# The transposes of a job's activations set behind the next job's tokens, and the gather indices set ahead of the job table, in a one-core kernel with routed experts

## The chip, the cores and the metric

The kernel runs on one core of one Trainium2 chip. Its time is the device time of one execution in microseconds, and a figure for a kernel is the median of several executions. A profiled execution is a further one, with a time of its own and a trace of every engine.

## What is computed

One decoder layer over 512 tokens of 1024 channels in float32: a token mixer (a gated recurrence and a convolution, merged and projected), then a mixture of 16 expert networks of which each token takes two, then a norm. The change lies in the mixture alone:

```python
def _moe(h, w_router, router_bias, w_gate, w_up, w_down):
    ...
    w = w / jnp.sum(w, axis=-1, keepdims=True)
    ...
    for e in range(N_EXPERTS):
        a = jax.nn.silu(hf @ w_gate[e]) * (hf @ w_up[e])
        y = y + comb[:, e:e + 1] * (a @ w_down[e])
```

## The kernel before

**Jobs.** The kernel routes the tokens on the chip. The two choices of each token are sorted by expert and cut into jobs of 64 tokens of one expert. In the profiled execution there are 24 jobs. Jobs are worked in rounds of three lanes (`LANES`), each lane with weight buffers of its own (`ew`, six chunks of 1 MB). The 64 rows of a job use half of TensorE's width, so every product is split into two halves over the columns (`GT` = 2).

**One job on TensorE (PE).** `gate(j)` is 32 matmuls (L874) into one bank of the PSUM tile `proj`, `up(j)` 32 more into its other bank, `tokens(j+1)` the four 128x128 transposes (L864) of the next job's rows `xg`, `act_t` the two 128x128 transposes (L896) of an activation tile `a_t` into a bank of the PSUM tile `ha`, and `down` 16 matmuls (L910) into another bank of `ha`. In the kernel before, PE works lane by lane in the order gate(j), act_t(j-1), up(j), tokens(j+1), down(j-1). The first three lanes are written out, the rest is a loop of rounds.

**The other engines.** ScalarE (ACT) takes silu of the gate's bank (L1134) and copies the transposed tokens to `heT` (L1140), which gate(j+1) waits for. VectorE (DVE) does, per job, `product` (L1713: `a_t` = silu times up), `act_out` (L1719: the transposed activations copied from `ha` to `aT`) and `y_out` (L1724: the result of down, times a row of gains, into `y_sb`). GpSimd (POOL) gathers the rows of the job after the next by index (L1831, an indirect DMA, 25 in all) and scatters the result (L1842). SyncE (SP) loads the weights of the next rounds, chunk by chunk, as gate, up and down report themselves done.

**Waits that the change touches.** `act_t(j)` waits for `s_a` (product j done) and `s_at` (the copy before done). `down(j)` waits for `s_at` (the copy j done), and for `s_y` (result j-1 out of its bank). `product(j)` waits for the silu, for `s_up`, and for `s_ad` (the transposes of job j-1 done, so that `a_t` may be written). As there was one buffer `aT`, the copy j-1 also waited for `s_dn` (down j-2 done).

**Ahead of the loop.** DVE works out a few tables from the routing. PE multiplies two one-hot matrices (L853) into a table of token indices, and reports it by `s_ix`. From it DVE makes `idx_s` and `idx_g` (L1696 to L1702), the latter reported by `s_ig`, for which the first indexed gather on POOL waits (that of job 1: job 0's rows are gathered by a matmul). The job table `jobs_i` (up to L1680, reported by `s_jb`) says which expert each position has. SP reads it before its first refill, and ACT waits for it before its first silu. `wsel` (up to L1693) holds the two weights of each token and is used at the very end. Small DVE steps there go through the helper `tt_`, whose line is L1527.

Of the kernel before, what the change touches and what calls it, by code (L numbers as in the profile page):

```python
# [33 lines left out]
P = 128  # L34
# [59 lines left out]
def trunk_kernel(nc, xT, x, cols, consts, masks, w_ada, b_ada_row, w_in, w_o_hgrn, w_o_conv,  # L94
# [15 lines left out]
    with ctx:  # L110
# [10 lines left out]
        def at(name, where, shape, dt=F32, plus=0):  # L121
            return nc.alloc_sbuf_tensor_at(name, shape, dt, offset=placed[where] + plus)
# [88 lines left out]
        aT = at("aT", "K", [P, 4 // GT, P])  # L211
# [357 lines left out]
        def _(pe):  # L569
# [329 lines left out]
            def down(j, r, s, first=False):  # L899
                pe.wait_ge(s_at, j + 1)  # L900
                if not first:
                    pe.wait_ge(s_y, j)
                for c in (4, 5):
                    pe.wait_ge(s_er[s][c], r * 16 + (32 if s == 2 else 16))
                    w = expert_view(s, c)
                    for k in range(2):
                        fb = 2 * (c - 4) + k
                        i_, c_ = fb // (4 // GT), fb % (4 // GT)
                        for i in range(GT):
                            mm = pe.matmul(ha[JS * i:JS * i + JS, 1, 0:DG_], aT[:, c_, JS * i_:JS * i_ + JS],  # L910
                                           w[:, k, DG_ * i:DG_ * i + DG_], start=(fb == 0), stop=(fb == 3))
                mm.then_inc(s_dn, 1)

            def lane(j, r, s, back, first=False, second=False):
                gate(j, r, s, first)
                if not first:
                    act_t(j - 1, second)
                up(j, r, s, first)
                tokens(j + 1)
                if not first:  # L920
                    down(j - 1, back, (s - 1) % LANES, second)
# [9 lines left out]
            act_t(last * LANES + (LANES - 1))  # L931
# [238 lines left out]
        def _(dve):  # L1170
# [343 lines left out]
            def settle():  # L1514
                dve.wait_ge(s_r, n_r[0])
# [20 lines left out]
            for tt in range(TT):  # L1536
# [133 lines left out]
            settle()  # L1670
            by_lane = lambda ap: ap.rearrange("p (s r) -> p s r", s=LANES)
# [22 lines left out]
            dve.wait_ge(s_ix, 1)  # L1694
            table = pp[:, 704:704 + NPOS]
            go(dve.tensor_scalar(rt[:, 10, 0:NPOS], table, 0.0, float(PADIDX), ALU.is_equal, ALU.mult))  # L1696
            go(dve.scalar_tensor_tensor(rt[:, 11, 0:NPOS], table, float(GT), part[:, 0:1].broadcast_to([P, NPOS]),
                                        ALU.mult, ALU.add))
            settle()
            tt_(idx_s[:, :], rt[:, 10, 0:NPOS], rt[:, 11, 0:NPOS], ALU.add)  # L1700
            settle()
            dve.tensor_single_scalar(idx_g[:, :], idx_s[:, :], GT * T - 1, ALU.bitwise_and).then_inc(s_ig, 1)  # L1702
# [12 lines left out]
            def act_out(j, first=False):  # L1715
                dve.wait_ge(s_ad, j + 1)
                if not first:
                    dve.wait_ge(s_dn, j)
                dve.tensor_copy(aT[:, :, :].rearrange("p c n -> p (c n)"), ha[:, 0, 0:FG]).then_inc(s_at, 1)  # L1719
# [6 lines left out]
            def lane(j, first=False, second=False):  # L1726
                if not first:
                    act_out(j - 1, second)
                product(j, first)
                if not first:  # L1730
                    y_out(j - 1)

            for s in range(LANES):
                lane(s, s == 0, s == 1)
            last = last_round(dve)
            with dve.Fori(1, last + 1) as rr:
                for s in range(LANES):
                    lane(rr * LANES + s)
            act_out(last * LANES + (LANES - 1))
# [177 lines left out]
```

## Time and profile before

| | us |
|---|---|
| time, median of three runs | 876.65 |
| lowest and highest | 876.29, 877.86 |
| the profiled execution | 877.76 |
| its span in the trace | 875.9 |
| PE busy | 818.2 (93%) |
| DVE busy | 474.8 (54%) |
| ACT busy | 202.0 (23%) |
| POOL busy | 142.8 (16%) |

The profiled execution is 1.11 us above the median, and 1.9 us of it lie outside the span. The expert loop runs from about 566 to 848 us of the span. In the rows below PE is a matmul and PEld the load of its stationary operand. SPq is SP's queue. Lines of one form that follow each other are merged, so a row's length runs from the start of the first to the end of the last. A matmul's end is modelled, its start is recorded.

### The profile page before, as it was taken

How to read it: one execution, taken by the hardware profiler on the slowest of the kernel's cores; microseconds unless marked ns; L12 is line 12 of the kernel's file. 1: busy time of each engine (PE TensorE's matmuls, PEld its weight loads, DVE VectorE, ACT ScalarE, POOL GpSimd, SP SyncE). 2: the span in 40 equal slices, each digit the busy share in tenths (PEclk: the TensorE clock that was granted, in tenths of full speed). 3: DMA queues.
4: the chain of work that ended last, by engine and by line, in shares of the span. 5: the costliest groups of instructions: out<-in, count | busy, mean ns of one | idle time of the engine just before them, and what ended most of it. 6: DMA issues, size and time to landing. Idle time of an engine off the chain costs nothing.

```text
span 875.9 us, 14246 instructions
## 1 busy us (share of the span) xinstructions
PE 818.2 (93%) x5766; PEld 599.1 (68%) x5766; DVE 474.8 (54%) x637; ACT 202.0 (23%) x261; POOL 142.8 (16%) x200
## 2 busy tenths in 40 slices
PE   2899999999999999999999999889999999999960
PEld 0578889889799878787888899655555555555530
DVE  3649996987698965878777655701111111111117
ACT  3441211122422134622222342200000000000012
POOL 0000321321323200410000000022222222222220
PEclk9999998999999999999999999999999999999995
DMA  9923231212121121258775758998999999998316
GB/s 316 369 75 97 96 97 49 98 49 96 49 97 50 54 93 49 98 192 281 247 240 192 263 194 337 400 381 333 337 394 396 399 391 400 395 395 308 134 35 278
DMA packets 102207, 191.59 MB, mean 219 GB/s; under 512 B 4151, under 2 KB 41287, under 8 KB 102161
## 3 DMA queue, kind: packets, MB, share of 16 engines
q1 hardware_dynamic: 89042, 160.79, 50.6%
q10 hardware_dynamic: 9168, 19.40, 6.6%
q0 software_dynamic: 3952, 10.76, 3.4%
q8 instruction: 33, 0.54, 0.3%
q14 instruction: 12, 0.10, 0.0%
HBM read 182.54 MB, written 10.49 MB: 220 GB/s over the span
## 4 chain that ended last, share of the span: by engine, by line
PE 84%; DVE 6%; DMA 3%; SPq 3%; issue 2%; ACT 1%; POOL 0%; ACTq 0%; DVEq 0%; POOLq 0%
PE proj L874 19%; PE proj L572 15%; PE proj L574 14%; PE proj L573 14%; PE ha L910 10%; PE pp L678 2%; SPq L476 2%; DMA ada_w<-in_w_ada 2%; PE pp L864 2%; PE ha L896 1%; SPq L479 1%; PE pp L656 1%; PE ha L708 1%; PE pp L733 1%; PE ha L745 1%
## 5 line engine op out<-in xcount | busy, mean ns | idle before, releaser
L874 PE MATMUL proj<-ew,heT 128*64 128x256 f32 x1536 | 175.0, 381 | 0.7 <-ACT heT L1140 0.7
L874 PEld LDWEIGHTS proj<-ew,heT 128*64 128x64 f32 x1536 | 108.7, 137 | 65.4 <-issue 16.4
L572 PE MATMUL proj<-h_hi,w_hi 128*128 128x512 f32 x368 | 146.2, 397 | 3.8 <-DVE h_lo L1242 3.2
L574 PE MATMUL proj<-h_hi,w_lo 128*128 128x512 f32 x368 | 143.4, 390 | 0.0
L573 PE MATMUL proj<-h_lo,w_hi 128*128 128x512 f32 x368 | 143.3, 389 | 0.0
L1364 DVE SCALAR_TENSOR_TENSOR acc<-u_t,cols_t,acc 128x512 f32<-128x512 f32 x120 | 91.1, 808 | 0.6
L1201 DVE TENSOR_TENSOR w_lo<-w_raw,w_hi 128x2048 fp32r<-128x2048 f32 x35 | 80.2, 2291 | 15.8 <-ACT w_hi L957 15.8
L910 PE MATMUL ha<-ew,aT 128*64 128x512 f32 x384 | 87.7, 598 | 0.9 <-DVE aT L1719 0.9
L957 ACT ACTIVATE w_hi<-w_raw 128x2048 fp32r<-128x2048 f32 x36 | 68.7, 1909 | 69.6 <-PE proj L574 44.9
L572 PEld LDWEIGHTS proj<-h_hi,w_hi 128*128 128x128 f32 x368 | 69.1, 188 | 22.5 <-issue 8.4
L574 PEld LDWEIGHTS proj<-h_hi,w_lo 128*128 128x128 f32 x368 | 69.1, 188 | 14.6
L573 PEld LDWEIGHTS proj<-h_lo,w_hi 128*128 128x128 f32 x368 | 69.1, 188 | 14.2 <-issue 0.5
L1724 DVE TENSOR_TENSOR y_sb<-ha,rows 128x512 f32<-128x512 f32 x24 | 16.6, 692 | 90.5 <-PE ha L910 90.5
L1827 POOL COPY gi<-idx_g 128x1 int32 (+1 forms) x25 | 4.7, 188 | 325.0 <-DVE idx_g L1702 191.8
L910 PEld LDWEIGHTS ha<-ew,aT 128*64 128x64 f32 x384 | 25.5, 136 | 46.1 <-issue 45.8
L1713 DVE TENSOR_TENSOR a_t<-proj,sg_t 128x256 f32<-128x256 f32 x24 | 10.2, 424 | 78.2 <-PE proj L874 78.2
L1719 DVE COPY aT<-ha 128x256 f32<-128x256 f32 x24 | 10.2, 424 | 73.8 <-PE ha L896 73.8
L1469 DVE SCALAR_TENSOR_TENSOR ada_acc<-ada_p,cact,ada_acc 128x512 f32<-128x512 f32 x64 | 47.9, 751 | 3.0 <-DMA ada_p<-in_w_ada 1.2
L1134 ACT ACTIVATE sg_t<-proj 128x256 f32<-128x256 f32 x24 | 9.2, 385 | 150.4 <-PE proj L874 150.4
L572 PE MATMUL proj<-w_hi,h_hi 128*128 128x256 f32 x128 | 38.6, 302 | 0.0
L1140 ACT ACTIVATE heT<-pp 128x512 f32<-128x512 f32 x25 | 14.9, 597 | 101.9 <-PE pp L864 101.9
L573 PE MATMUL proj<-w_lo,h_hi 128*128 128x256 f32 x128 | 37.7, 295 | 0.0
(254 smaller groups left out, 1237.3 us busy)
## 6 DMA issues: line engine op xcount, KB each, us to landing
ew<-in_w_gate SPq DMA_DIRECT2D x32, 1024.0 KB, 15.2
ew<-in_w_up SPq DMA_DIRECT2D x32, 1024.0 KB, 15.2
ew<-in_w_down SPq DMA_DIRECT2D x32, 1024.0 KB, 14.5
w_raw<-in_w_in SPq DMA_DIRECT2D x28, 1024.0 KB, 5.1
ada_p<-in_w_ada ACTq DMA_DIRECT2D x16, 1024.0 KB, 5.2
ada_w<-in_w_ada SPq DMA_DIRECT2D x8, 1024.0 KB, 13.7
w_raw<-in_w_o_hgrn SPq DMA_DIRECT2D x4, 1024.0 KB, 5.5
w_raw<-in_w_out SPq DMA_DIRECT2D x4, 1024.0 KB, 10.0
```

Source lines behind the costliest of these rows:

```text
L476: sp.dma_start(ada_w[i][:, :, :], wa[:, 4 * h:4 * h + 4, c0:c0 + T]).then_inc(s_ada[i], 16)
L572: pe.matmul(outap, a_hi, b_hi, start=first, stop=False)
L573: pe.matmul(outap, a_hi, b_lo, start=False, stop=False)
L574: return pe.matmul(outap, a_lo, b_hi, start=False, stop=last)
L678: mm = pe.matmul(pp[64 * j:64 * j + keys, 32 * u:32 * u + 32], k_t[:, h, t0:t0 + keys], tblk(q_t[:, h, t0:t0 + 64], m, 1), start=True, sto ...
L864: mm = pe.transpose(pp[:, P * c:P * c + P], xg[:, P * c:P * c + P], ident)
L874: mm = pe.matmul(out_ps[JS * i:JS * i + JS, 0:FG], heT[:, c_, JS * j_:JS * j_ + JS], w[:, k, FG * i:FG * i + FG], start=(kb == 0), stop=(k ...
L910: mm = pe.matmul(ha[JS * i:JS * i + JS, 1, 0:DG_], aT[:, c_, JS * i_:JS * i_ + JS], w[:, k, DG_ * i:DG_ * i + DG_], start=(fb == 0), stop= ...
L957: act.activation(w_hi[:, n % 2, :], w_raw[:, n % 2, :], ACT.Copy).then_inc(s_hi, 1)
L1201: dve.tensor_tensor(w_lo[:, n % 2, :], w_raw[:, n % 2, :], w_hi[:, n % 2, :].bitcast(F32), ALU.subtract).then_inc(s_lo, 1)
L1364: dve.scalar_tensor_tensor(acc[:, ct, :], src, tap, acc[:, ct, :], ALU.mult, ALU.add).then_inc(s_cv, 1)
L1469: dve.scalar_tensor_tensor(dst, ada_p[g % 2][:, k, :], cact[:, kk:kk + 1], dst, ALU.mult, ALU.add).then_inc(s_aa, 1)
```

## The change

There are three edits.

1. On PE and on DVE the transposes and the copy of job j move from the next lane into job j's own: PE's order becomes gate(j), up(j), tokens(j+1), act_t(j), down(j-1), and DVE's becomes product(j), act_out(j), y_out(j-1), where it was act_out(j-1), product(j), y_out(j-1).
2. `aT` becomes three buffers, one per lane, and the copy no longer waits for `s_dn`.
3. Ahead of the loop, DVE waits for `s_ix` and makes the gather indices first, then the job table and the token weights.

```diff
--- before.py
+++ after.py
@@ -208,7 +208,7 @@
         heT = at("heT", "F", [P, KT // GT, P], F32, 4096)
         sg_t = at("sg_t", "F", [P, FG], F32, 6144)
         a_t = at("a_t", "F", [P, FG], F32, 7168)
-        aT = at("aT", "K", [P, 4 // GT, P])
+        aT = [at(f"aT{s}", "K", [P, 4 // GT, P], F32, 4 * P * (4 // GT) * s) for s in range(LANES)]
         gfin = at("gfin", "TMP", [P, D])
         fin = [at("fin0", "HT", [P, 2, D]), at("fin1", "HT", [P, 2, D], F32, 8192),
                at("fin2", "HT", [P, 2, D], F32, 16384), at("fin3", "HT", [P, 2, D], F32, 24576)]
@@ -907,16 +907,15 @@
                         fb = 2 * (c - 4) + k
                         i_, c_ = fb // (4 // GT), fb % (4 // GT)
                         for i in range(GT):
-                            mm = pe.matmul(ha[JS * i:JS * i + JS, 1, 0:DG_], aT[:, c_, JS * i_:JS * i_ + JS],
+                            mm = pe.matmul(ha[JS * i:JS * i + JS, 1, 0:DG_], aT[s][:, c_, JS * i_:JS * i_ + JS],
                                            w[:, k, DG_ * i:DG_ * i + DG_], start=(fb == 0), stop=(fb == 3))
                 mm.then_inc(s_dn, 1)
 
             def lane(j, r, s, back, first=False, second=False):
                 gate(j, r, s, first)
-                if not first:
-                    act_t(j - 1, second)
                 up(j, r, s, first)
                 tokens(j + 1)
+                act_t(j, first)
                 if not first:
                     down(j - 1, back, (s - 1) % LANES, second)
 
@@ -928,7 +927,6 @@
             with pe.Fori(1, last + 1) as r:
                 for s in range(LANES):
                     lane(r * LANES + s, r, s, r if s else r - 1)
-            act_t(last * LANES + (LANES - 1))
             down(last * LANES + (LANES - 1), last, LANES - 1)
 
 
@@ -1668,29 +1666,6 @@
             settle()
             go(dve.tensor_reduce(rt[:, 12, 0:NPOS], ge, AX.X, ALU.add))
             settle()
-            by_lane = lambda ap: ap.rearrange("p (s r) -> p s r", s=LANES)
-            tt_(by_lane(kept)[:, :, 1:MAXR], by_lane(rt[:, 12, 0:NPOS])[:, :, 1:MAXR], by_lane(rt[:, 12, 0:NPOS])[:, :, 0:MAXR - 1],
-                ALU.is_equal)
-            settle()
-            go(dve.scalar_tensor_tensor(kept, kept, float(KEPT), rt[:, 12, 0:NPOS], ALU.mult, ALU.add))
-            settle()
-            go(dve.tensor_scalar(jobs_i[:, 0:NPOS], kept, -1.0, None, ALU.add))
-            go(dve.tensor_scalar(jobs_i[:, NPOS:NPOS + 1], n_rounds, -1.0, None, ALU.add))
-            settle()
-            dve.memset(nst[:, 1:2], 0.0).then_inc(s_jb, 1)
-
-
-            tt_(rt[:, 15:17, :], twice(r(0)), rt[:, 13:15, :], ALU.mult)
-            settle()
-            go(dve.tensor_reduce(wsel[:, :, :].rearrange("p a b -> p (a b)"),
-                                 rt[:, 15:17, :].rearrange("p c (a e) -> p (c a) e", e=NE), AX.X, ALU.add))
-            settle()
-            tt_(r(18, 16, 20), wsel[:, 0, :], wsel[:, 1, :], ALU.add)
-            settle()
-            go(dve.reciprocal(r(18, 20, 24), r(18, 16, 20)))
-            settle()
-            tt_(wsel[:, 0, :], wsel[:, 0, :], r(18, 20, 24), ALU.mult)
-            tt_(wsel[:, 1, :], wsel[:, 1, :], r(18, 20, 24), ALU.mult)
             dve.wait_ge(s_ix, 1)
             table = pp[:, 704:704 + NPOS]
             go(dve.tensor_scalar(rt[:, 10, 0:NPOS], table, 0.0, float(PADIDX), ALU.is_equal, ALU.mult))
@@ -1700,6 +1675,29 @@
             tt_(idx_s[:, :], rt[:, 10, 0:NPOS], rt[:, 11, 0:NPOS], ALU.add)
             settle()
             dve.tensor_single_scalar(idx_g[:, :], idx_s[:, :], GT * T - 1, ALU.bitwise_and).then_inc(s_ig, 1)
+            by_lane = lambda ap: ap.rearrange("p (s r) -> p s r", s=LANES)
+            tt_(by_lane(kept)[:, :, 1:MAXR], by_lane(rt[:, 12, 0:NPOS])[:, :, 1:MAXR], by_lane(rt[:, 12, 0:NPOS])[:, :, 0:MAXR - 1],
+                ALU.is_equal)
+            settle()
+            go(dve.scalar_tensor_tensor(kept, kept, float(KEPT), rt[:, 12, 0:NPOS], ALU.mult, ALU.add))
+            settle()
+            go(dve.tensor_scalar(jobs_i[:, 0:NPOS], kept, -1.0, None, ALU.add))
+            go(dve.tensor_scalar(jobs_i[:, NPOS:NPOS + 1], n_rounds, -1.0, None, ALU.add))
+            settle()
+            dve.memset(nst[:, 1:2], 0.0).then_inc(s_jb, 1)
+
+
+            tt_(rt[:, 15:17, :], twice(r(0)), rt[:, 13:15, :], ALU.mult)
+            settle()
+            go(dve.tensor_reduce(wsel[:, :, :].rearrange("p a b -> p (a b)"),
+                                 rt[:, 15:17, :].rearrange("p c (a e) -> p (c a) e", e=NE), AX.X, ALU.add))
+            settle()
+            tt_(r(18, 16, 20), wsel[:, 0, :], wsel[:, 1, :], ALU.add)
+            settle()
+            go(dve.reciprocal(r(18, 20, 24), r(18, 16, 20)))
+            settle()
+            tt_(wsel[:, 0, :], wsel[:, 0, :], r(18, 20, 24), ALU.mult)
+            tt_(wsel[:, 1, :], wsel[:, 1, :], r(18, 20, 24), ALU.mult)
             for i in range(1, GT):
                 tk = slice(JS * i, JS * i + JS)
                 go(dve.tensor_copy(rows[tk, 3, 0:DG_], rows[tk, 3, DG_ * i:DG_ * i + DG_]))
@@ -1712,31 +1710,27 @@
                     dve.wait_ge(s_ad, j)
                 dve.tensor_tensor(a_t[:, :], proj[:, 1, 0:FG], sg_t[:, :], ALU.mult).then_inc(s_a, 1)
 
-            def act_out(j, first=False):
+            def act_out(j, s):
                 dve.wait_ge(s_ad, j + 1)
-                if not first:
-                    dve.wait_ge(s_dn, j)
-                dve.tensor_copy(aT[:, :, :].rearrange("p c n -> p (c n)"), ha[:, 0, 0:FG]).then_inc(s_at, 1)
+                dve.tensor_copy(aT[s][:, :, :].rearrange("p c n -> p (c n)"), ha[:, 0, 0:FG]).then_inc(s_at, 1)
 
             def y_out(j):
                 dve.wait_ge(s_dn, j + 1)
                 dve.wait_ge(s_ys, j * 16 + 16)
                 dve.tensor_tensor(y_sb[:, :], ha[:, 1, 0:DG_], rows[:, 3, 0:DG_], ALU.mult).then_inc(s_y, 1)
 
-            def lane(j, first=False, second=False):
-                if not first:
-                    act_out(j - 1, second)
+            def lane(j, s, first=False):
                 product(j, first)
+                act_out(j, s)
                 if not first:
                     y_out(j - 1)
 
             for s in range(LANES):
-                lane(s, s == 0, s == 1)
+                lane(s, s, s == 0)
             last = last_round(dve)
             with dve.Fori(1, last + 1) as rr:
                 for s in range(LANES):
-                    lane(rr * LANES + s)
-            act_out(last * LANES + (LANES - 1))
+                    lane(rr * LANES + s, s)
             y_out(last * LANES + (LANES - 1))
```

PE in the loop of rounds, second lane. L896 is act_t, L864 tokens, L910 down, L874 gate (`ew_0`, `ew_1`) and up (`ew_2`, `ew_3`). A piece of the difference:

```order
 L874 MATMUL proj<-ew_0_137,heT 64x256 x8
 L874 MATMUL proj<-ew_1_138,heT 64x256 x8
-L896 MATMUL ha<-con_t,a_t 128x128 x2
 L874 MATMUL proj<-ew_2_139,heT 64x256 x8
 L874 MATMUL proj<-ew_3_140,heT 64x256 x8
 L861 REGISTER_ALU
 L864 MATMUL pp<-con_t,xg 128x128 x4
-L910 MATMUL ha<-ew_4_135,aT 64x512 x4
-L910 MATMUL ha<-ew_5_136,aT 64x512 x4
+L896 MATMUL ha<-con_t,a_t 128x128 x2
+L910 MATMUL ha<-ew_4_135,aT_154 64x512 x4
+L910 MATMUL ha<-ew_5_136,aT_154 64x512 x4
```

The two transposes leave the place between gate and up and stand between tokens and down, and down reads a buffer of its lane.

DVE in the same lane, with the semaphores that each instruction waits for (`act_transposed` is `s_ad`, `down_done` is `s_dn`). Before:

```order
L1719 COPY aT<-ha 128x256 [waits down_done,act_transposed]
L1709 REGISTER_ALU
L1713 TENSOR_TENSOR a_t<-proj,sg_t 128x256 [waits act_transposed,up_done,silu_done]
L1723 ISA [waits down_done]
L1724 TENSOR_TENSOR y_sb<-ha,rows 128x512 [waits y_scattered]
```

After, where L1711 is the product, L1715 the copy and L1720 y_out:

```order
L1707 REGISTER_ALU
L1711 TENSOR_TENSOR a_t<-proj,sg_t 128x256 [waits act_transposed,up_done,silu_done]
L1715 COPY aT_155<-ha 128x256 [waits act_transposed]
L1719 ISA [waits down_done]
L1720 TENSOR_TENSOR y_sb<-ha,rows 128x512 [waits y_scattered]
```

The copy comes behind the product and waits for the transposes alone.

DVE ahead of the loop. Before, L1677 to L1680 end the job table, L1685 to L1690 and the L1527 rows around them are the token weights, L1696 to L1702 the indices:

```order
L1677 TENSOR_SCALAR jobs_i<-rt 128x33
L1678 TENSOR_SCALAR jobs_i<-rt 128x1
L1680 MEMSET nst 128x1
L1527 TENSOR_TENSOR rt<-rt 128x128
L1685 TENSOR_REDUCE wsel<-rt 128x8
L1527 TENSOR_TENSOR rt<-wsel 128x4
L1690 RECIPROCAL rt<-rt 128x4
L1527 TENSOR_TENSOR wsel<-wsel,rt 128x4 x2
L1696 TENSOR_SCALAR rt<-pp 128x33
L1697 SCALAR_TENSOR_TENSOR rt<-pp,part 128x33
L1527 TENSOR_TENSOR idx_s<-rt 128x33
L1702 TENSOR_SCALAR idx_g<-idx_s 128x33
```

After, L1667 is what was L1669, L1671 to L1677 are the indices, L1682 to L1687 the job table:

```order
L1667 TENSOR_REDUCE rt<-rt 128x33
L1671 TENSOR_SCALAR rt<-pp 128x33
L1672 SCALAR_TENSOR_TENSOR rt<-pp,part 128x33
L1525 TENSOR_TENSOR idx_s<-rt 128x33
L1677 TENSOR_SCALAR idx_g<-idx_s 128x33
L1525 TENSOR_TENSOR rt<-rt 128x3x10
L1682 SCALAR_TENSOR_TENSOR rt<-rt 128x33
L1684 TENSOR_SCALAR jobs_i<-rt 128x33
L1685 TENSOR_SCALAR jobs_i<-rt 128x1
L1687 MEMSET nst 128x1
```

The four steps of the indices come ahead of five steps of the job table and six of the weights. Nothing of SP, ACT or POOL is moved.

## Rows read from the trace of the kernel before

**Rows 1.** The page: shares of the last chain, by engine.
```profile
PE 84%; DVE 6%; DMA 3%; SPq 3%; issue 2%; ACT 1%; POOL 0%; ACTq 0%; DVEq 0%; POOLq 0%
```

**Rows 2.** Windows, expert loop: start:end, length, busy (count) per engine, PEclk, DMA share, GB/s.
```profile
606.00:820.00 214.00, 214.00 (x1582) 113.36 (x1579) 28.14 (x55) 18.27 (x37) 51.97 (x112) 1.00 0.97 367
```

**Rows 3.** The page's groups: busy us, mean ns, idle just before, releaser.
```profile
L910 PE MATMUL ha<-ew,aT 128*64 128x512 f32 x384 | 87.7, 598 | 0.9 <-DVE aT L1719 0.9
...
L1713 DVE TENSOR_TENSOR a_t<-proj,sg_t 128x256 f32<-128x256 f32 x24 | 10.2, 424 | 78.2 <-PE proj L874 78.2
```

**Rows 4.** Timeline, third job, start us, length us, engine, line, [idle<-releaser].
```profile
591.25 0.20 PEld L896 LDWEIGHTS ha<-con_t,a_t 128*128 128x128 f32 x2 [0.39 <-issue]
...
591.62 3.67 PE L874 MATMUL proj<-ew,heT 128*64 128x256 f32 x32
...
595.22 0.42 PEld L864 LDWEIGHTS pp<-con_t,xg 128*128 128x128 f32 x4 [0.39 <-issue]
...
595.40 0.42 DVE L1713 TENSOR_TENSOR a_t<-proj,sg_t 128x256 f32<-128x256 f32 x1 [3.25 <-PE proj L874]
595.81 0.20 PEld L910 LDWEIGHTS ha<-ew,aT 128*64 128x64 f32 x4 [0.17 <-issue]
...
595.92 0.60 ACT L1140 ACTIVATE heT<-pp 128x512 f32<-128x512 f32 x1 [4.17 <-PE pp L864]
```

**Rows 5.** The same timeline where the expert loop begins.
```profile
565.05 1.13 PE L853 MATMUL pp<-job,slot 128*64 128x33 f32 x32 [0.60 <-DVE job L1662]
565.56 0.70 DVE L1669 TENSOR_REDUCE rt<-rt 128x33 f32<-128x528 f32 x1
...
567.06 0.06 DVE L1680 MEMSET nst<- 128x1 f32 x1
...
568.24 0.19 DVE L1696 TENSOR_SCALAR rt<-pp 128x33 f32<-128x33 f32 x1
...
568.79 0.18 DVE L1702 TENSOR_SCALAR idx_g<-idx_s 128x33 int32<-128x33 int32 x1
...
570.08 1.06 POOL L1831 DMA_INDIRECT xg<-h_rows,gi  x1 [0.33 <-issue]
571.44 0.97 SPq L457 DMA_DIRECT2D ew<-in_w_gate  x2
...
574.71 0.66 PE L864 MATMUL pp<-con_t,xg 128*128 128x128 f32 x4 [1.60 <-DMA xg<-h_rows,gi]
575.40 0.60 ACT L1140 ACTIVATE heT<-pp 128x512 f32<-128x512 f32 x1 [5.26 <-PE pp L864]
...
576.05 3.67 PE L874 MATMUL proj<-ew,heT 128*64 128x256 f32 x32 [0.69 <-ACT heT L1140]
...
583.62 0.42 PEld L864 LDWEIGHTS pp<-con_t,xg 128*128 128x128 f32 x4 [0.38 <-issue]
...
584.15 0.42 DVE L1713 TENSOR_TENSOR a_t<-proj,sg_t 128x256 f32<-128x256 f32 x1 [3.60 <-PE proj L874]
```

**Rows 6.** One line of the program, the gather L1831: landing of its 25 DMAs.
```profile
DMA to landing us min/median/max: 3.2/6.2/7.3
```

**Rows 7.** Windows of 1 us around the first gather, columns as in Rows 2.
```profile
572.00:573.00 1.00, 1.00 (x11) 0.52 (x7) 0.00 (x0) 0.00 (x0) 0.00 (x0) 1.00 0.97 338
573.00:574.00 1.00, 0.11 (x2) 0.00 (x0) 0.42 (x1) 0.00 (x0) 0.00 (x0) 1.00 0.96 236
```

**Rows 8.** Timeline where the expert loop ends, all engines.
```profile
838.82 0.42 PEld L864 LDWEIGHTS pp<-con_t,xg 128*128 128x128 f32 x4 [0.39 <-issue]
...
839.41 0.20 PEld L910 LDWEIGHTS ha<-ew,aT 128*64 128x64 f32 x4 [0.17 <-issue]
...
843.21 0.69 DVE L1724 TENSOR_TENSOR y_sb<-ha,rows 128x512 f32<-128x512 f32 x1 [3.79 <-PE ha L910]
843.81 0.41 DVE L1719 COPY aT<-ha 128x256 f32<-128x256 f32 x1
...
844.35 0.20 PEld L910 LDWEIGHTS ha<-ew,aT 128*64 128x64 f32 x4 [1.16 <-issue]
```

More of the change, by code:

```diff
@@ L1670, in _ @@
             settle()
+            dve.wait_ge(s_ix, 1)
+            table = pp[:, 704:704 + NPOS]
+            go(dve.tensor_scalar(rt[:, 10, 0:NPOS], table, 0.0, float(PADIDX), ALU.is_equal, ALU.mult))
+            go(dve.scalar_tensor_tensor(rt[:, 11, 0:NPOS], table, float(GT), part[:, 0:1].broadcast_to([P, NPOS]),
+                                        ALU.mult, ALU.add))
+            settle()
+            tt_(idx_s[:, :], rt[:, 10, 0:NPOS], rt[:, 11, 0:NPOS], ALU.add)
+            settle()
+            dve.tensor_single_scalar(idx_g[:, :], idx_s[:, :], GT * T - 1, ALU.bitwise_and).then_inc(s_ig, 1)
             by_lane = lambda ap: ap.rearrange("p (s r) -> p s r", s=LANES)
@@ L1693, in _ @@
             tt_(wsel[:, 1, :], wsel[:, 1, :], r(18, 20, 24), ALU.mult)
[L1694 to L1698, printed above, removed]
-            settle()
-            tt_(idx_s[:, :], rt[:, 10, 0:NPOS], rt[:, 11, 0:NPOS], ALU.add)
-            settle()
-            dve.tensor_single_scalar(idx_g[:, :], idx_s[:, :], GT * T - 1, ALU.bitwise_and).then_inc(s_ig, 1)
             for i in range(1, GT):
```

## The prediction

> **What bounds the kernel now.** I read four views in this order. The chain that ended last comes first: PE has 84% of it [rows 1]. Then the windows of the expert loop, since every edit acts there or just ahead of it: from 606 to 820 us PE is busy for 214.00 of 214.00 us at a granted clock of 1.00, while DVE is busy for 28 us [rows 2]. So one more wait on PE is paid in full unless it is shorter than what PE has queued, and work taken off DVE is worth nothing. DMA's busy share is 0.97 beside it, so the weights come little faster than they are used. Third, the groups: down (L910) sat idle 0.9 us in all, released by the copy to `aT`, which happened once, at the end of the loop; within the loop the present order hides every hand-over [rows 3]. Last, the timeline of a job, which shows how much cover each hand-over has [rows 4], of the loop's start [rows 5] and of its end [rows 8].
>
> **Edit 1, inside the loop.** Let T be the start of tokens(j+1) on PE. Before, act_t(j) came a down and a gate later, some 7 us behind its product. Now only four transposes lie between up(j) and act_t(j). In the third job T is 595.22, DVE's product starts at 595.40 and PE's next work, the first load of down, starts at 595.81 [rows 4]. So the cover is 0.59 us. The product starts at T + 0.18 and takes 0.424 [rows 3], so it ends at T + 0.60. The hand-over from DVE to PE is read at the loop's end: the copy ends at 843.81 + 0.41 = 844.22 and PE's load starts at 844.35, which is 0.13 [rows 8]. act_t can start at T + 0.60 + 0.13 = T + 0.73, where PE would have been free at T + 0.59. The new wait is 0.14 us. Its bounds: a hand-over from ACT to PE took 0.05 (the copy to `heT` ends at 575.40 + 0.60 = 576.00, gate starts at 576.05 [rows 5]), which would leave 0.06; and the load of the first operand, if it had been hidden, would come on top, at most 0.20 for the two loads together [rows 4], which would make 0.34. I take 0.14, since the row for DVE is the same pair of engines, and since the cold start costs nothing in the nearest rows: from the start of tokens to ACT's copy it is 0.69 us behind a wait (574.71 to 575.40 [rows 5]) and 0.70 without one (595.22 to 595.92 [rows 4]).
>
> Of 24 jobs, job 0 and job 23 are treated apart, which leaves 22: 22 x 0.14 = **+3.1 us**. Behind the waiting transposes stand down(j-1) and gate(j+1) on PE, so all of it is paid. What the move takes out of the place between gate and up, 0.37 us a job (591.25 to the up at 591.62 [rows 4]), comes back between tokens and down: no gain. On DVE the copy now stands between product(j) and y_out(j-1). It is ready some 0.5 us after act_t starts, y_out must wait for down in any case, and down takes 3.8 us to reach it (839.41 to 843.21 [rows 8]): nothing. The removed wait for `s_dn` and the third of the buffers free nothing either, as the copy waited for the transposes last. On ACT `heT` is copied at the same distance from T as before, with act_t and down to cover it. POOL's gathers follow T and have a whole job of 11.6 us for at most 7.3 us of landing [rows 6].
>
> In job 1 the product started 0.53 behind T, not 0.18 (583.62 to 584.15 [rows 5]). The row names no cause. If that comes again, act_t(1) waits 0.35 longer: **+0.35**, which I take in.
>
> **Edit 3, ahead of the loop.** PE waited 1.60 us for the first indexed gather before tokens(1), which started at 574.71 [rows 5]. The indices ran from 568.24 to 568.79 + 0.18 = 568.97, 0.73 us. They now follow L1669, which ends at 566.26. Their table is there by then: PE's row ends at 565.05 + 1.13 = 566.18 and DVE sees such an end some 0.1 later, so the moved wait for `s_ix` costs DVE 0 to 0.1. The indices are ready at 566.29 + 0.73 = 567.02, 1.95 us sooner, and the gather issues at 568.13 instead of 570.08. When it lands is the open term. It took 4.6 us (570.08 to 574.7), in a stretch in which the traffic fell from full to 338 and 236 GB/s [rows 7]; the median of all 25 is 6.2, the longest 7.3 [rows 6]. With 4.6 it lands at 572.7, before PE comes to tokens(1) at 574.71 - 1.60 = 573.11: 1.60 gained. With 6.2 it lands at 574.3: 0.4 gained. With 7.3 it would be 575.4, a loss of 0.7, but traffic thins out from 572 on in either case. I take a landing at 573.8, between the first two: **-0.9**.
>
> Behind the wait for tokens(1) stands gate(1), 1.34 us later, since it waits for `heT` (576.05 - 574.71). act_t(0), which stood after gate(1), now falls into that gap: PE's up(0) ended at 573.11, so product(0), which starts about 0.15 later and takes 0.42, is done before 573.8. Its 0.37 us leave the path: **-0.37**.
>
> The job table is ready at 567.12 + 0.73 = 567.85. SP's first refill came 4.3 us behind it, at 571.44 [rows 5], and would come at 572.2. It loads for the next round, which begins 28 us later (599.3, two jobs of 11.6 after 576.05), so nothing waits for it, and ACT's first silu also waits for gate(0), whose 32 matmuls end one up of about 3.6 us ahead of 573.11, at 569.5, later than the table. The wait for `s_ix` also holds the weights of the tokens, used after the loop.
>
> The Trainium skill's page "SBUF — State Buffer", section "SBUF: two separate sides", speaks against this edit: while DVE copies float32 from SBUF to SBUF, GpSimd can't write the descriptors of its DMA. The moved gather issues beside DVE's copy L1705 and the weights, where before DVE was idle; by that rule it would be held to about 0.3 us more and the sum would be 0.3 higher. No row of the kernel before has the two side by side.
>
> **The end.** Before, down(23) started at 844.35, T + 5.53 with T = 838.82, waiting for the copy. Now act_t(23) is at T + 0.73, down(22) 0.37 later at T + 1.10, its result is taken out from T + 4.90 (3.80 later) for 0.69 us, and down(23), which needs that bank, starts 0.13 later at T + 5.72. The copy's wait of 0.9 is gone, and y_out's takes its place: **+0.2**.
>
> **Sum:** 3.1 + 0.35 - 0.9 - 0.37 + 0.2 = **+2.4 us**. The profiled execution, 877.76, becomes 880.2. It stood 1.1 above the median, so the median becomes 876.65 + 2.4 = **879.1 us**.
>
> **Rivals.**
> A, the wait also exposes an operand load. Then each of 22 jobs pays about 0.15 more (half to all of the 0.20), the sum is 5.7 and the time 882.4. Against it stand the equal 0.69 and 0.70 above. 
> B, faster: the product is ready in time. If PE's release from DVE, or the product itself, came 0.14 sooner than my rows, the loop would cost nothing, and with the gather fully hidden the time is 876.65 - 1.60 - 0.37 + 0.2 = 874.9. The place is the seam behind tokens; with the gather's full gain it is faster from a wait of under 0.08 on (22 x 0.08 = 1.8). The row of 0.13 is against it, ACT's 0.05 for it.
> C, the weight stream is the true bound and swallows PE's waits: DMA share 0.97 [rows 2]. Then only the start counts, 876.65 - 1.3 + 0.2 = 875.6. Against it: PE was never idle in those 214 us.
> D, the indices come late, because the table on PE ends later than I read or the gather lands no sooner. The sum is then 3.1 + 0.35 + 0.2 - 0.37 = 3.3 and the time 880.0.
>
> **How the numbers follow.** The forecast has 0.68, A 0.11, B 0.07, C 0.06, D 0.08. The forecast's own spread is a wait of 0.10 to 0.20 a job (2.2 to 4.4) and the start's -0.7 to -2.0, which gives 877.1 to about 881; the range goes on toward A, to 881.8. A difference of 0.2%, 1.75 us, is what a measurement can tell here, so "slower" begins at 878.4 and "faster" ends at 874.9. Of the forecast 0.46 lies above 878.4 and 0.22 within; A and D are slower (0.19); B is split 0.05 faster, 0.02 same; C is 0.01 faster, 0.05 same. Slower 0.65, same 0.29, faster 0.06.
>
> **What the profile after would show.** L896 has an idle of about 0.14 before it in each job, released by the product, and the jobs follow each other at 11.74 instead of 11.60 us. The gather issues at about 568.1, the idle before tokens(1) falls from 1.60 to about 0.7, and L896 appears once between tokens(1) and gate(1). The last down waits for y_out, not for the copy. PEclk stays 1.00 through the loop. I am wrong if the distance between jobs grows by less than 0.08 or more than 0.25 us, or if the gather lands later than before.

## The result, and the profile after

The changed kernel takes 875.02 us (median of 20 runs), the kernel before 876.61 us beside it, 1.6 us more. The ratio is worked out from the fast runs alone (one run of the kernel before, of 1412.26 us, was slow) and not from the two medians; it is 0.9964, with a 95% interval of 0.995 to 0.9978: faster by 0.2 to 0.5%. A slowdown of 2.4 us was forecast. The profiled execution took 874.57 us, with a span of 872.7.

The page of the changed kernel, the chain by engine and the group of down:

```profile
PE 82%; DVE 7%; DMA 5%; SPq 3%; issue 2%; ACT 2%; POOL 0%; ACTq 0%; DVEq 0%; POOLq 0%
...
L910 PE MATMUL ha<-ew,aT 128*64 128x512 f32 x384 | 87.9, 599 | 1.0 <-DVE y_sb L1720 1.0
```

The wait of down that the group names is now for y_out, which takes the result before out of its bank (1.0 us, at the end), where it was for the copy [rows 3]. Next, the timeline of the third job, the answer to [rows 4]:

```profile
593.11 0.42 PEld L864 LDWEIGHTS pp<-con_t,xg 128*128 128x128 f32 x4 [0.38 <-issue]
593.12 0.66 PE L864 MATMUL pp<-con_t,xg 128*128 128x128 f32 x4
593.29 0.42 DVE L1711 TENSOR_TENSOR a_t<-proj,sg_t 128x256 f32<-128x256 f32 x1 [6.27 <-PE proj L874]
593.76 0.20 PEld L896 LDWEIGHTS ha<-con_t,a_t 128*128 128x128 f32 x2 [0.23 <-DVE a_t L1711]
...
594.14 0.20 PEld L910 LDWEIGHTS ha<-ew,aT 128*64 128x64 f32 x4 [0.17 <-issue]
...
597.20 0.14 PEld L874 LDWEIGHTS proj<-ew,heT 128*64 128x64 f32 x2 [0.29 <-issue]
597.62 7.08 PE L874 MATMUL proj<-ew,heT 128*64 128x256 f32 x64
...
604.63 0.42 PEld L864 LDWEIGHTS pp<-con_t,xg 128*128 128x128 f32 x4 [0.38 <-issue]
...
605.28 0.20 PEld L896 LDWEIGHTS ha<-con_t,a_t 128*128 128x128 f32 x2 [0.23 <-DVE a_t L1711]
```

The wait is there: L896 is released by the product, 0.65 us behind the start of tokens. But from one tokens to the next are 604.63 - 593.11 = 11.52 us, where the kernel before had 11.60. Gate and up now run as one piece. The chain of waits shows that piece, for the kernel before:

```profile
587.86 3.45 PE proj L874 x32
591.32 0.37 PE ha L896 x2
591.69 3.60 PE proj L874 x32
595.29 0.59 PE pp L864 x4
```

and for the changed one:

```profile
597.79 6.91 PE proj L874 x64
604.70 0.59 PE pp L864 x4
```

With the transposes in the middle gate and up took 3.45 + 0.37 + 3.60 = 7.42 us, now 6.91: 0.51 less, though the two transposes take 0.37 there. The start and the end of the loop, the answers to [rows 5] and [rows 8]:

```profile
563.75 1.12 PE L853 MATMUL pp<-job,slot 128*64 128x33 f32 x32 [0.60 <-DVE job L1660]
...
566.85 1.06 POOL L1825 DMA_INDIRECT xg<-h_rows,gi  x1 [0.41 <-issue]
...
573.20 0.66 PE L864 MATMUL pp<-con_t,xg 128*128 128x128 f32 x4 [1.38 <-DMA xg<-h_rows,gi]
...
573.69 0.38 PE L896 MATMUL ha<-con_t,a_t 128*128 128x128 f32 x2
...
574.54 7.13 PE L874 MATMUL proj<-ew,heT 128*64 128x256 f32 x64 [0.47 <-ACT heT L1138]
...
581.60 0.42 PEld L864 LDWEIGHTS pp<-con_t,xg 128*128 128x128 f32 x4 [0.38 <-DMA xg<-h_rows,gi]
...
581.77 0.43 DVE L1711 TENSOR_TENSOR a_t<-proj,sg_t 128x256 f32<-128x256 f32 x1 [7.24 <-PE proj L874]
```

```profile
835.16 0.42 PEld L864 LDWEIGHTS pp<-con_t,xg 128*128 128x128 f32 x4 [0.39 <-issue]
...
839.98 0.69 DVE L1720 TENSOR_TENSOR y_sb<-ha,rows 128x512 f32<-128x512 f32 x1 [3.26 <-PE ha L910]
840.80 0.20 PEld L910 LDWEIGHTS ha<-ew,aT 128*64 128x64 f32 x4 [1.84 <-issue]
```

The gather issued 3.10 us behind L853's start, where it was 5.03, and yet tokens(1), which waits for it, came only 0.2 us sooner: it took 6.3 us, where it had taken 4.6. Taken apart by the starts of tokens, the two traces give this (us):

| piece | before | after | difference |
|---|---|---|---|
| L853 to tokens(1) | 9.66 | 9.45 | -0.21 |
| tokens(1) to tokens(2) | 8.91 | 8.40 | -0.51 |
| tokens(2) to tokens(24), 22 jobs | 255.20 | 253.56 | -1.64 |
| tokens(24) to the last down | 5.53 | 5.64 | +0.11 |
| together | 279.30 | 277.05 | **-2.25** |

22 distances of 11.515 would be 1.87 less; one of them was 11.79, as PE waited for the weights of a down. The remaining difference of the spans, 0.95 us, lies outside this stretch: the table's matmuls started 1.30 us sooner in this trace (in the traces of all these kernels, alike up to there, they started between 563.2 and 565.3), and the part behind the last down took 0.3 more.

### The profile page after: what moved, and what is told of

It is laid out like the page before. It is cut to its first block, busy times and chain, and to the rows that moved or that the text cites. A ratio compares the mean times of both kernels' runs of the same rounds, so it can differ in the third digit from the quotient of the medians.

```text
span 872.7 us, 14217 instructions
## 1 busy us (share of the span) xinstructions
PE 815.8 (93%) x5766; PEld 600.4 (69%) x5766; DVE 474.7 (54%) x637; ACT 202.0 (23%) x261; POOL 142.6 (16%) x200
## 4 chain that ended last, share of the span: by engine, by line
PE 82%; DVE 7%; DMA 5%; SPq 3%; issue 2%; ACT 2%; POOL 0%; ACTq 0%; DVEq 0%; POOLq 0%
PE proj L874 16%; PE proj L572 15%; PE proj L573 14%; PE proj L574 14%; PE ha L910 8%; PE pp L678 2%; SPq L457 2%; DMA ew<-in_w_down 2%; PE pp L864 1%; DMA xt_t<-in_xT 1%; PE ha L586 1%; PE ha L896 1%; PE ha L708 1%; PE pp L656 1%; PE pp L733 1%
## 5 line engine op out<-in xcount | busy, mean ns | idle before, releaser
L874 PE MATMUL proj<-ew,heT 128*64 128x256 f32 x1536 | 170.0, 379 | 0.5 <-ACT heT L1138 0.5
L874 PEld LDWEIGHTS proj<-ew,heT 128*64 128x64 f32 x1536 | 111.1, 137 | 64.3 <-issue 12.6
L1711 DVE TENSOR_TENSOR a_t<-proj,sg_t 128x256 f32<-128x256 f32 x24 | 10.2, 425 | 146.9 <-PE proj L874 146.9
L910 PE MATMUL ha<-ew,aT 128*64 128x512 f32 x384 | 87.9, 599 | 1.0 <-DVE y_sb L1720 1.0
L1720 DVE TENSOR_TENSOR y_sb<-ha,rows 128x512 f32<-128x512 f32 x24 | 16.6, 692 | 79.3 <-PE ha L910 79.3
L910 PEld LDWEIGHTS ha<-ew,aT 128*64 128x64 f32 x384 | 25.4, 136 | 47.1 <-issue 45.9
L574 PE MATMUL proj<-w_hi,h_lo 128*128 128x256 f32 x128 | 37.6, 294 | 0.0
L572 PE MATMUL proj<-w_hi,m_hi 128*128 128x256 f32 x128 | 37.1, 290 | 0.0
```

What stands on the lines that cost most here:

```text
L572: pe.matmul(outap, a_hi, b_hi, start=first, stop=False)
L574: return pe.matmul(outap, a_lo, b_hi, start=False, stop=last)
L874: mm = pe.matmul(out_ps[JS * i:JS * i + JS, 0:FG], heT[:, c_, JS * j_:JS * j_ + JS], w[:, k, FG * i:FG * i + FG], start=(kb == 0), stop=(k ...
L910: mm = pe.matmul(ha[JS * i:JS * i + JS, 1, 0:DG_], aT[s][:, c_, JS * i_:JS * i_ + JS], w[:, k, DG_ * i:DG_ * i + DG_], start=(fb == 0), st ...
L1720: dve.tensor_tensor(y_sb[:, :], ha[:, 1, 0:DG_], rows[:, 3, 0:DG_], ALU.mult).then_inc(s_y, 1)
```

## The experiments

Diffs are against the changed kernel, unless the text says otherwise. "Distance" is from one tokens(j+1) to the next. "By the pieces" is the sum of the four pieces in the table above, from one trace. Each ratio is to the kernel before, run beside that kernel: its median there was 876.97 us for `table_only`, `loop_only`, `transposes_behind_up` and `gather_first`, 878.90 for the two with the pair, `copy_wait_last` and `all_three`, and 878.13 for the other two. So times of different groups can't be set against each other, and the readings below rest on the distances and pieces.

**Each edit alone.** `table_only` is the kernel before with the indices ahead of the job table. `loop_only` is the changed kernel with the job table first again.

```diff
 # loop_only
-            dve.wait_ge(s_ix, 1)
...
-            dve.tensor_single_scalar(idx_g[:, :], idx_s[:, :], GT * T - 1, ALU.bitwise_and).then_inc(s_ig, 1)
             by_lane = lambda ap: ap.rearrange("p (s r) -> p s r", s=LANES)
...
             tt_(wsel[:, 1, :], wsel[:, 1, :], r(18, 20, 24), ALU.mult)
+            dve.wait_ge(s_ix, 1)
...
+            dve.tensor_single_scalar(idx_g[:, :], idx_s[:, :], GT * T - 1, ALU.bitwise_and).then_inc(s_ig, 1)
```

> Only edit 3 on the kernel before: gather indices ahead of the job table, the loop as it was. Theory 1 (the gain of the change lies in the loop, where taking the transposes out from between gate and up removes two changes of matmul shape a job): the distance between jobs stays 11.60 us, the first gather issues some 2 us sooner measured from the table's matmuls, but lands hardly sooner, so the time is 0.2 us under the kernel before, about 876.4. Rival 2 (the table's order is what brought the gain): 2 to 3 us under the kernel before.

> Only edits 1 and 2: the transposes behind the next tokens and the three buffers, with the indices behind the job table as before. Theory 1: distance between jobs 11.52 us, wait at tokens(1) 1.6 us as before, act_t(0) hidden in it, so 22 x 0.085 + 0.37 + 0.14 - 0.1 = 2.3 us under the kernel before, about 874.3. Rival 2: no faster than the kernel before.

Measured: `table_only` 876.88 us, ratio 0.9986 (0.9965 to 1.0007), all distances 11.60. `loop_only` 876.23 us, ratio 0.9979 (0.9964 to 0.9994), distances 11.51 to 11.52 but for two, of 11.84 and 11.96. The start of the loop in `table_only`:

```profile
564.66 1.12 PE L853 MATMUL pp<-job,slot 128*64 128x33 f32 x32 [0.61 <-DVE job L1662]
...
567.75 1.06 POOL L1831 DMA_INDIRECT xg<-h_rows,gi  x1 [0.41 <-issue]
...
574.07 0.66 PE L864 MATMUL pp<-con_t,xg 128*128 128x128 f32 x4 [1.35 <-DMA xg<-h_rows,gi]
```

and in `loop_only`:

```profile
563.30 1.13 PE L853 MATMUL pp<-job,slot 128*64 128x33 f32 x32 [0.61 <-DVE job L1660]
...
568.32 1.06 POOL L1825 DMA_INDIRECT xg<-h_rows,gi  x1 [0.33 <-issue]
...
573.54 0.66 PE L864 MATMUL pp<-con_t,xg 128*128 128x128 f32 x4 [2.18 <-DMA xg<-h_rows,gi]
...
582.95 0.44 PE L896 MATMUL ha<-con_t,a_t 128*128 128x128 f32 x2 [0.33 <-DVE a_t L1711]
```

The loop's edit carries the shorter distance, as those of `loop_only` are the changed kernel's and those of `table_only` are the old ones. The times alone don't say so: the two intervals overlap almost wholly. By the pieces `table_only` is 0.25 us under the kernel before and `loop_only` 0.95, where 2.3 were expected. It lost at the start (tokens(1) came 10.24 us behind L853, after a wait of 2.18 and not 1.6), on weights (the 11.96) and on one wait of act_t(1), 0.33 us. The table's edit moves tokens(1) from 9.66 to 9.41; since the two traces without it have 9.66 and 10.24 and the changed kernel 9.45, it is worth 0.2 to 0.8 us there. The wait of act_t(1) is the late product of job 1 in [rows 5]. Both traces with the indices behind the job table have it (0.50 and 0.53 us behind tokens), the changed kernel's (581.60 to 581.77) and that of `table_only` have 0.17. It goes with the table's order; why, no run shows.

**What a transpose costs by its place.** Two transposes of a constant, waiting for nothing, are added in each job, into an unused bank: between gate and up in `pair_in_gate_up`, behind act_t in `pair_behind_act_t`.

```diff
                 gate(j, r, s, first)
+                for c in range(2):
+                    pe.transpose(ha[:, 2, P * c:P * c + P], con_t[:, 0:P], ident)
                 up(j, r, s, first)
```

> The changed kernel with two transposes of the constant unit matrix more, into an unused bank, between gate and up of each job. They wait for nothing. Theory 1 (seams): the pair costs its own 0.29 us (two of the 0.147 us at which transposes follow each other) and twice a change of shape, 0.51 us or so in all, distance between jobs 12.03 us, some 12 us over the changed kernel. Rival 3 (the place of a transpose does not matter): the same cost as in the run with the pair behind act_t.

> The changed kernel with the same two transposes more, but right behind act_t, next to other transposes. Theory 1 (seams): 0.29 us a job, distance between jobs 11.81 us, some 7 us over the changed kernel, 5 us less than with the pair between gate and up. Rival 3: no difference between the two places.

Measured: 886.24 us, ratio 1.0089 (1.0058 to 1.0121), distance 12.03; and 879.22 us, ratio 1.0002 (0.9982 to 1.0022), distance 11.73. The pair in the middle (L917):

```profile
599.08 3.62 PE L874 MATMUL proj<-ew,heT 128*64 128x256 f32 x32
...
602.63 0.20 PEld L917 LDWEIGHTS ha<-con_t 128*128 128x128 f32 x2 [0.38 <-issue]
602.64 0.44 PE L917 MATMUL ha<-con_t 128*128 128x128 f32 x2
...
603.00 3.67 PE L874 MATMUL proj<-ew,heT 128*64 128x256 f32 x32
```

The pair beside act_t (L920):

```profile
595.36 0.44 PE L896 MATMUL ha<-con_t,a_t 128*128 128x128 f32 x2
...
595.63 0.38 PE L920 MATMUL ha<-con_t 128*128 128x128 f32 x2
...
595.94 0.20 PEld L910 LDWEIGHTS ha<-ew,aT 128*64 128x64 f32 x4 [0.17 <-issue]
```

The same two instructions cost 12.03 - 11.515 = 0.52 us between gate and up, and 11.73 - 11.515 = 0.21 us beside other transposes. The rival, that the place doesn't matter, is refuted by 0.3 us a job. I had forecast 0.29 for the second place, from four transposes in 0.59 us; that span includes the change to the next shape, and a further transpose in a row costs some 0.11. The added pair waits for nothing, so its 0.52 us are the price of the place and not of a wait. What in the change from 64-wide work to 128-wide and back costs the 0.3 us is not shown; one part of it is seen, as the pair's first load starts with its matmul (602.63 and 602.64), where the first load of gate starts 0.42 us ahead of it (597.20 and 597.62 above).

**The transposes beside tokens, without a fresh product.** On the new table order and the one buffer of before, act_t(j-1) stands behind up(j), ahead of tokens(j+1):

```diff
                 gate(j, r, s, first)
-                if not first:
-                    act_t(j - 1, second)
                 up(j, r, s, first)
+                if not first:
+                    act_t(j - 1, second)
                 tokens(j + 1)
```

> The new table order, one buffer aT, and on PE the order gate(j), up(j), act_t(j-1), tokens(j+1), down(j-1): the two transposes of the job before stand next to the four of tokens, without a wait for a fresh product. Theory 1 (changes of shape cost 0.14 us a job): gate to tokens without a break 7.01 us, no wait before L896 and distance between jobs 11.46 us, 0.06 under the changed kernel; in all 23 x 0.14 + 0.2 = 3.4 us under the kernel before, about 873.2. Rival 3 (the gain comes from the place of the transposes behind tokens or from the three buffers, not from the seams): distance 11.60 us and about 876.4.

Measured: 874.40 us, ratio 0.9976 (0.9956 to 0.9996). By the pieces this is 2.0 us under the kernel before, where 3.4 were expected. Two distances of three are 11.45, the third is 11.62 (11.64 once), and one was 12.05 for want of weights. One job of either kind:

```profile
603.77 0.44 PE L896 MATMUL ha<-con_t,a_t 128*128 128x128 f32 x2
...
604.35 0.42 DVE L1719 COPY aT<-ha 128x256 f32<-128x256 f32 x1 [6.68 <-PE ha L896]
...
604.92 0.20 PEld L910 LDWEIGHTS ha<-ew,aT 128*64 128x64 f32 x4 [0.51 <-issue]
...
615.42 0.44 PE L896 MATMUL ha<-con_t,a_t 128*128 128x128 f32 x2
...
615.89 0.42 DVE L1719 COPY aT<-ha 128x256 f32<-128x256 f32 x1 [6.48 <-PE ha L896]
...
616.37 0.20 PEld L910 LDWEIGHTS ha<-ew,aT 128*64 128x64 f32 x4 [0.32 <-DVE aT L1719]
```

The gain needs neither the three buffers nor the place behind tokens: it is enough that gate and up are one piece and that the pair stands beside other transposes. That 11.45 came as expected is luck. The expectation took 0.14 us a job for the seams and nothing else. By the runs with the pair the move is worth 0.31, and 0.15 of it go back in a wait that the expectation didn't have: down starts 0.95 us behind L896 (615.42 to 616.37), since it waits for the copy, where six transposes in a row would take 0.59 + 0.21 = 0.80. In every third job (lane 0) the copy starts 0.58 us behind L896 here (0.56 in the later rounds), not 0.47, and down loads 0.15 behind the copy's end, not 0.06.

**What a hand-over costs.** Two runs bear on 0.05 against 0.13 us. `copy_wait_last` is the run above with down's wait for the copy put behind its two other waits; `product_wait_last` is the changed kernel with the two waits of act_t exchanged:

```diff
             def act_t(j, first=False):
-                pe.wait_ge(s_a, j + 1)
                 if not first:
                     pe.wait_ge(s_at, j)
+                pe.wait_ge(s_a, j + 1)
```

> The kernel with act_t(j-1) right behind up(j), and down's wait for the copy put last of its three waits, so that in the first lane of a round it stands on the matmul and no longer on a sequencer instruction ahead of it. Theory 6 (a release seen by a sequencer instruction reaches PE's load some 0.1 us later than one seen by the matmul, and together with the loop's registers costs 0.18 us every third job): every job at 11.45 us, no 11.62, 7 x 0.17 = 1.2 us under the run with the transposes behind up, less what the weights give back. Rival 7 (the third job is slower for the loop's branch): every third job stays at 11.62.

> The changed kernel with the two waits ahead of act_t exchanged, so that the wait for the product, which comes last in time, is also the last of the two in the program. Theory 9 (PE gets past a late event 0.05 us after it when it is the first of an instruction's waits, and 0.13 us when it is the last): L896 starts 0.73 us behind tokens as the prediction had it, not 0.65, and the distance between jobs is 11.60 us, 1.8 us over the changed kernel in all. Rival 10 (the 0.13 us belonged to the engine's long idleness or to the sequencer instruction there): 11.52 us, no change.

Measured: `copy_wait_last` 876.50 us, ratio 0.9976 (0.9958 to 0.9994), distances 11.54, 11.54 and 11.62; `product_wait_last` 875.90 us, ratio 0.9977 (0.9956 to 0.9998), distance 11.575. In the trace of `copy_wait_last` tokens(1) to tokens(2) took 10.27 us, where it took 8.67 in `transposes_behind_up`; the granted clock read 0.50 there from 576 to 579 us, and 1.00 again from 580. That happened once, ahead of the distances given. A job of lane 1 in it, and the timeline of `product_wait_last`:

```profile
619.60 0.42 DVE L1720 COPY aT<-ha 128x256 f32<-128x256 f32 x1 [6.49 <-PE ha L896]
...
620.14 0.23 PEld L911 LDWEIGHTS ha<-ew,aT 128*64 128x64 f32 x4 [0.38 <-issue]
```

```profile
604.80 0.42 PEld L864 LDWEIGHTS pp<-con_t,xg 128*128 128x128 f32 x4 [0.39 <-issue]
...
604.97 0.42 DVE L1711 TENSOR_TENSOR a_t<-proj,sg_t 128x256 f32<-128x256 f32 x1 [6.27 <-PE proj L874]
...
605.51 0.20 PEld L896 LDWEIGHTS ha<-con_t,a_t 128*128 128x128 f32 x2 [0.30 <-issue]
```

The product ends at 605.39 and PE loads at 605.51, 0.12 later; in the changed kernel it was 593.29 + 0.42 = 593.71 to 593.76, 0.05. `product_wait_last` came as its theory has it: L896 0.71 us behind tokens, not 0.65, and 0.06 us more a job (0.08 had been expected). `copy_wait_last` did not: two jobs of three became slower by 0.09, and the third stayed at 11.62.

Its edit did the opposite of what its expectation says. In the trace each wait stands either on the load itself or on an instruction of the sequencer ahead of it, and the rows of PEld tell the two apart: a load that waited itself names its releaser (`<-DVE a_t L1711`, `<-DVE aT L1719`), one behind such an instruction says `issue`. Put last, the wait for the copy stood on the sequencer in all 24 jobs, and the hand-over took 0.12 us in each. Put first, as in `transposes_behind_up`, it stood on the load in 16 jobs, 0.05, and on a sequencer instruction that also works out registers in lane 0 and at the loop's end, 0.14 and 0.12. The wait for the product stands on the load in 23 jobs of the changed kernel, 0.05, and on the sequencer in 23 of `product_wait_last`, 0.12. So theory 6 has the cause right (a release seen by the sequencer reaches PE's load 0.07 to 0.09 us later), and theory 9 holds only as far as the order in the program decides where the wait stands: in lane 0 and at the loop's end the wait is the first in the program and the hand-over is slow all the same. The rest of the third job's 0.17 us is on DVE, whose copy starts 0.09 us later there, also behind a sequencer instruction that waits; no run moved that one.

**Why the gather doesn't land sooner.** SP holds the last two chunks of lane 2 back until the first gather has landed:

```diff
             sp.wait_ge(s_lg, TT)
+            sp.wait_ge(s_g, 16)
             for c in (4, 5):
                 expert_load(sp, 1, 2, c)
```

> The changed kernel, but SP loads the last two weight chunks of lane 2 only once the first gather has landed. Theory 4 (the gather waits behind weights in flight): it lands 3.2 to 4 us after its issue, not 6.3, the 1.38 us of idle before tokens(1) goes, and the time is up to 1.4 us under the changed kernel, less what later waits for weights give back (0 to 1.5 us). Rival 5 (the gather's 6 us are its own): idle unchanged, time unchanged or up to 1.5 us longer.

Measured: 873.95 us, ratio 0.9958 (0.9941 to 0.9976). Its timeline (L865 is tokens, the lines stand one lower):

```profile
565.32 1.12 PE L854 MATMUL pp<-job,slot 128*64 128x33 f32 x32 [0.60 <-DVE job L1661]
...
568.41 1.06 POOL L1826 DMA_INDIRECT xg<-h_rows,gi  x1 [0.41 <-issue]
...
571.98 1.37 SPq L457 DMA_DIRECT2D ew<-in_w_down  x2
573.31 0.42 PEld L865 LDWEIGHTS pp<-con_t,xg 128*128 128x128 f32 x4 [0.39 <-issue]
```

and its waits for weights (us in all, times, longest):

```profile
PEld ha L911 <- DMA ew<-in_w_down: 2.0, 2, 1.2
...
PE ha L911 <- DMA ew<-in_w_down: 0.6, 2, 0.4
```

The gather had landed when SP issued the held chunks, so it took at most 3.6 us instead of 6.3: it was slow for the weights in flight, not by itself, nor for DVE's steps beside its issue, which are the same here. Tokens(1) starts 7.99 us behind the table's matmuls, not 9.45, without a wait. One later down stretched its job to 12.43 us for want of weights, another to 11.59, and from tokens(1) to tokens(24) 0.7 us of the 1.46 were given back. By the pieces of the table above this kernel is 3.0 us under the kernel before and 0.7 under the changed one. The times alone don't separate it from the changed kernel, as the intervals overlap.

**Together.** `all_three` and `behind_up_gather_first` both have the transposes behind up and the held chunks; the first has the copy's wait last as well.

> The kernel with act_t(j-1) right behind up(j), the wait for the copy last, and SP's last two chunks of lane 2 behind the first gather. If the three gains add up: 3.4 + 1.2 + 1.3 = 5.9 us under the kernel before, about 871. Rival 8 (the stream of weights becomes the bound and gives part back): the waits for ew<-in_w_down, 1.2 us in the changed kernel, grow to 3 us or more and the time is 872 to 874.

> act_t(j-1) right behind up(j) with the copy's wait first, as in the run of that name, and SP's last two chunks of lane 2 behind the first gather. No wait before tokens(1); distances of 11.45, 11.45 and 11.62 us by lane. If the two gains add: 4.5 us under the kernel before and 2 under the changed one. Rival 8 (the weights give it back): the waits for ew<-in_w_down grow to 2 to 3 us and the time is like that of the run with the gather first alone.

Measured: 874.62 us, ratio 0.9952 (0.9932 to 0.9971), and 873.88 us, ratio 0.9957 (0.9943 to 0.9971). Neither adds up. Tokens(1) comes at 7.99 in both, but the distances are 11.54, 11.54, 11.62 in the first, with one of 12.18, and in the second 11.45, 11.45, 11.62 with one of 12.39, and the waits of PE's loads for the weights of down are 2.2 us in its trace against 1.2 in the changed kernel. By the pieces the first is 1.9 us under the kernel before and the second 2.8, about that of `gather_first` alone (3.0). The second can be added up: 2.0 of `transposes_behind_up`, 1.3 for tokens(1) (7.99 behind the table, where that run had 9.31), and 0.5 given back to the stream of weights. None of these versions is shown by its times to beat the changed kernel.

## Why the prediction was wrong

The step that failed is in the paragraph on edit 1: "What the move takes out of the place between gate and up, 0.37 us a job [...], comes back between tokens and down: no gain." The pair was costed by its own row, 591.25 to 591.62, in both places. Between gate and up it costs 0.51 to 0.52, since the 64 matmuls around it take 3.45 + 3.60 us cut and 6.91 uncut. Beside other transposes it costs 0.21. So the move by itself is worth -0.31 us a job, not 0. This is the sign of the whole: 22 x -0.31 = -6.8 us were put at nothing. The 3.45 and 3.60 for the same 32 matmuls stood in the chain of the kernel before; the working didn't compare them.

Point by point:

- **The new wait.** Forecast at 0.14 us a job. It came in each job, behind the product, as said. Its two parts were both off. The hand-over took 0.05, not 0.13. The row at the loop's end was chosen as that of the same pair of engines, but what counts is where the wait stands: on the sequencer there (its row says `1.16 <-issue`), on the load in the changed loop (`0.23 <-DVE a_t L1711`). It stands on the load also where ACT's copy released gate after 0.05 (PEld at 576.05 in the kernel before: `0.92 <-ACT heT L1140`), the row that the prediction set aside. And the cover was taken against the wrong thing: four transposes and then down took 0.59 us, six would take 0.59 + 0.21 = 0.80, and with the wait down starts 1.03 behind tokens (593.11 to 594.14). So the wait costs 0.23 us a job in place; the distances say 0.22 (-0.085 less the move's -0.31). Had the wait been the only effect, the kernel would have been 4.8 us slower. With the hand-over at 0.05 and everything else as in my working, the sum would have been +0.6 and the forecast "no change".
- **The sum of the loop.** +3.1 forecast, -1.64 measured (-1.87, and 0.23 back to the weights). This term alone is 4.7 us off, the whole forecast also 4.65 by the pieces (+2.4 against -2.25), and 4.0 by the medians (-1.6).
- **The late product of job 1**, +0.35: it didn't come. It belongs to the table's old order, as `loop_only` has it and `table_only` hasn't.
- **The gather**, -0.9: measured -0.21. That the indices come 1.95 us sooner was right (3.10 against 5.03 behind L853), and that the landing was the open term too. It took 6.3, about the median, and `gather_first` shows that this is the weights in flight. The landing taken, between the first two bounds, was too early.
- **act_t(0) in the gap of tokens(1)**, -0.37: it stands there, and with the seams it is -0.51.
- **The end**, +0.2: +0.11, with y_out's wait in place of the copy's, as said.
- **Rivals.** A, a load exposed by the wait: not as I put it. L896 starts 0.65 behind tokens, and what the waiting pair pays on top is that it goes like a pair by itself, 0.38 us to down (593.76 to 594.14), where it would have gone on in the row of transposes; that is in the 0.22. The rule of the Trainium skill (page "TensorE: Matmul & The Clock Gate", section "Architectural detail: the array is 16× 32×32, not 1× 128×128") that PE pulls operand loads ahead holds where down ends (in the changed kernel the first load of gate starts at 597.20, its first matmul at 597.62), but not at a change to transposes: load and matmul start together at tokens (593.11 and 593.12), and also at the added pair, which waits for nothing (602.63 and 602.64). So there was no early load to lose. B gave a time near the measured one, 874.9, by luck: its wait did not vanish, it cost 0.22 a job, and the gather was not hidden. C, that weights are the bound, is true of single jobs: waits for them grow as PE gets faster, from 0.3 (kernel before) to 1.2 (changed) to 2.2 us (`behind_up_gather_first`).
- **The lock between DVE and GpSimd** (page "SBUF — State Buffer", section "SBUF: two separate sides", of the Trainium skill): the gather's issue took 1.06 us on POOL beside DVE's steps and 1.06 before, when DVE was idle. No extra time shows, though DVE's float32 copy lay beside only the last 0.21 us of it (567.70 to 567.91).
- **As said**: the granted clock was 1.00 through the loop, L896 appears once between tokens(1) and gate(1), and the last down waits for y_out.

What none of the rivals held was a gain in the loop without a shorter wait.

## What to carry to other kernels

The price of a short instruction on PE depends on what stands beside it. Before pricing a move, compare the same block where it runs undisturbed and where it is cut; the difference belongs to the piece that cuts it, and a transpose belongs beside other transposes. A wait that the trace will show plainly can still come with a gain, so forecast the distance from one job to the next and not the wait alone. A transfer issued sooner may land no sooner: here 1.9 us at the issue were 0.2 at the landing, until the weights were held back. And before a hand-over is priced from a row, see whether the load of that row names its releaser or says `issue`.

## What was not expected of the hardware

- Two 128x128 float32 transposes cost 0.52 us between blocks of 64-wide matmuls and 0.21 beside other transposes, at a granted clock of 1.00 in both runs.
- PE's load starts 0.05 us after the event where the wait stands on the load itself, and 0.12 to 0.14 us after where it stands on a sequencer instruction ahead of it (the changed kernel, `transposes_behind_up`, `product_wait_last`, `copy_wait_last`). The order of the waits in the program moves it from one to the other, except where the sequencer works out registers for the loop.
- An indirect gather of 128 pieces of 2 KB took 6.3 us among 1 MB weight loads and at most 3.6 us with the last two of these held back.
